# High parts of the weight steps on GpSimd: a converting copy in place of a multiplication by one

**Profile.** How to read it: one execution, slowest core, us unless ns; L and a number is a source line. 1 busy time by engine, 2 the same in 40 slices (tenths; PEclk the granted TensorE clock), 3 DMA queues, 4 the chain that set the end, 5 groups by cost and what they waited for, 6 DMA issues and landing times. The chain is left out here.

```text
span 2425.6 us, 38853 instructions
## 1 busy us (share of the span) xinstructions
PE 2351.5 (97%) x16320; PEld 1770.0 (73%) x16320; DVE 1158.1 (48%) x1505; ACT 634.4 (26%) x1124; POOL 1732.2 (71%) x1228
## 2 busy tenths in 40 slices
PE   7999999999999999999999999999999999999999
PEld 5767677777777677777777677777777777777777
DVE  5123345557463675454250232466475547745442
ACT  4222222121221222333241223222122212324321
POOL 3676688668587778777637666877596787888774
PEclk9999999999999999999999999999999999999999
DMA  4623243233233435632445232533232243474223
GB/s 153 189 78 100 79 152 117 75 89 104 81 105 119 127 111 192 218 86 68 140 110 166 79 109 88 157 97 97 67 113 84 84 142 112 133 252 140 79 73 123
DMA packets 163568, 284.18 MB, mean 117 GB/s; under 512 B 28408, under 2 KB 35960, under 8 KB 161856
## 3 DMA queue, kind: packets, MB, share of 16 engines
q1 hardware_dynamic: 108352, 180.93, 26.6%
q10 hardware_dynamic: 55040, 100.77, 12.1%
HBM read 229.97 MB, written 51.64 MB: 116 GB/s over the span
## 5 line engine op out<-in xcount | busy, mean ns | idle before, releaser
L728 POOL TENSOR_SCALAR w_hi<-raw 128x512 fp32r<-128x512 f32 x552 | 903.7, 1637 | 490.8 <-PE ps_proj L769 404.7
L738 POOL TENSOR_TENSOR w_lo<-raw,w_hi 128x512 fp32r<-128x512 f32 (+1 forms) x640 | 832.8, 1302 | 155.0 <-ACT w_hi L1228 99.5
L769 PE MATMUL ps_proj<-h_hi,w_hi 128*128 128x512 f32 (+1 forms) x1760 | 734.8, 418 | 8.0 <-ACT stage L1218 5.0
L769 PE MATMUL ps_proj<-h_lo,w_hi 128*128 128x512 f32 (+1 forms) x1760 | 690.0, 392 | 0.0
L769 PE MATMUL ps_proj<-h_hi,w_lo 128*128 128x512 f32 x1728 | 676.9, 392 | 0.0
L769 PEld LDWEIGHTS ps_proj<-h_hi,w_hi 128*128 128x128 f32 (+1 forms) x1760 | 330.3, 188 | 112.4 <-issue 26.3
L769 PEld LDWEIGHTS ps_proj<-h_lo,w_hi 128*128 128x128 f32 (+1 forms) x1760 | 330.2, 188 | 74.1
L769 PEld LDWEIGHTS ps_proj<-h_hi,w_lo 128*128 128x128 f32 x1728 | 326.3, 189 | 68.7 <-issue 11.1
L784 PE MATMUL ps_proj<-w_hi,h_hi 128*128 128x512 f32 x448 | 184.6, 412 | 9.6 <-DVE arena L1644 9.2
L784 PE MATMUL ps_proj<-w_hi,h_lo 128*128 128x512 f32 x448 | 176.3, 393 | 0.0
L784 PE MATMUL ps_proj<-w_lo,h_hi 128*128 128x512 f32 x448 | 175.8, 392 | 0.0
(11 more groups left out here) (347 smaller groups left out, 3160.0 us busy)
## 6 DMA issues: line engine op xcount, KB each, us to landing
raw<-in_w_in_dram SPq DMA_DIRECT2D x480, 256.0 KB, 2.7
raw<-in_w_out_dram SPq DMA_DIRECT2D x128, 256.0 KB, 3.0
projected<-stage ACTq DMA_DIRECT2D x116, 256.0 KB, 2.8
arena<-projected ACTq DMA_DIRECT2D x90, 256.0 KB, 3.1
out_dram<-arena ACTq DMA_DIRECT2D x7, 1024.0 KB, 4.8
gated_hi<-arena ACTq DMA_DIRECT2D x24, 256.0 KB, 2.7
gated_lo<-arena ACTq DMA_DIRECT2D x24, 256.0 KB, 3.2
h_hi<-gated_hi SPq DMA_DIRECT2D x8, 768.0 KB, 12.9
```

What stands on the lines that cost most here:

```text
L728: nc.gpsimd.tensor_scalar(hi, src, 1.0, None, ALU.mult).then_inc(s_hi_split, 1)
L738: nc.gpsimd.tensor_tensor(lo, src, hi.bitcast(F32), ALU.subtract).then_inc(s_raw_split, 1)
L769: last = mm(ps_proj[rows, m, :], lhsT, rhs, start=(k == 0 and j == 0), stop=(k == KT - 1 and j == len(products) - 1))
```

**Starting point.**

| what | value |
|---|---|
| time, median of three runs | 2431.85 us (2427.43 to 2432.5) |
| profiled execution, its own time | 2427.41 us |
| its span in the profile | 2425.6 us |
| TensorE matmul, busy | 2351.5 us (97%) |
| GpSimd, busy | 1732.2 us (71%) |
| VectorE, busy | 1158.1 us (48%) |
| ScalarE, busy | 634.4 us (26%) |
| granted TensorE clock, mean | 0.993 of full |

**Reference program.**

```python
for l in range(DEPTH):                       # DEPTH = 2
    h = rms_norm(x, norm_g[l])
    p = h @ w_in[l]                          # 2048 x N_IN
    z, p_rw, p_ml, p_mla, p_da = _split(p, IN_WIDTHS)
    ...                                      # RWKV-7, mLSTM, MLA, differential attention
    y = concat(beta_A*A, beta_B*B, beta_C*C, beta_D*D) * silu(z)
    x = x + y @ w_out[l]                     # 2048 x 2048
```

**Change tried.** One instruction on GpSimd is replaced, at the same place, with the same input, output, wait and signal: a tensor_scalar that multiplies by 1.0 becomes a tensor_copy. Both read float32 and write fp32r, 128x512. It runs 552 times in an execution.

```diff
                         if HI_FIRST <= n < HI_LAST:
-                            nc.gpsimd.tensor_scalar(hi, src, 1.0, None, ALU.mult).then_inc(s_hi_split, 1)
+                            nc.gpsimd.tensor_copy(hi, src).then_inc(s_hi_split, 1)
                             pool.wait_ge(s_hi_split, of * (HI_LAST - HI_FIRST) + n - HI_FIRST + 1)
```

**Effect.** Run time went up by 0.55%.

The kernel after takes 2444.18 us (median, 2442.04 to 2445.86); the kernel before, run beside it, 2432.18 us. The ratio is 1.0055 (95% interval 1.0041 to 1.007): slower by 0.55%, some 12 us. The profiled executions differ by 17.2 us in span.

What follows compares the result with a forecast made beforehand. The prediction took TensorE, busy 97% of the span, as the bound. At most 3.1 us saved directly, plus perhaps 1 to 4 us through VectorE, led to 2429 us, between 2419 and 2440, with 0.56 for within 0.2%.

Steps and rivals of the forecast that it cites:

- TensorE is the bound: Whole kernel: TensorE is busy for 97% of the span, going from one projection matmul to the next where the change acts.
- it hardly waits for GpSimd: TensorE's waits for GpSimd's subtraction: 2.7 and 0.4 us in the whole run, so at most 3.1 us to gain directly.
- the copy would be cheaper than the multiplication: GpSimd's 552 high-part instructions: a copy takes 0.7 to 1.2 us against 1637 ns, saving some 240 to 500 us busy time.
- its waits for TensorE ahead of the high part: GpSimd before the high part: nearly all busy time saved becomes longer waiting for TensorE's buffers, 404.7 and 73.5 us before.
- the one on VectorE: VectorE may run faster beside a less busy GpSimd, giving 1 to 4 us more.
- the largest wait for VectorE: TensorE's largest wait for VectorE, 9.2 us, taken as the reason a faster VectorE matters by only 1 to 4 us.
- The route to a slower time that was named: GpSimd's copy uses a slower routine, about 2.6 us; its step becomes 3.9 us against TensorE's 2.72; chance of slower 0.14.
- Its 2490 us: Kernel time if the copy takes about 2.6 us, GpSimd's 490.8 us idle is used up and TensorE waits in dense stretches.

**Why the prediction was wrong.**

The prediction was no change, 2429 us between 2419 and 2440; measured were 2444.18 us, 0.55% slower.

- That TensorE is the bound, and that it hardly waits for GpSimd, held: this wait went from 3.1 to 1.8 us.
- That the copy would be cheaper than the multiplication held: 702 ns, at the lower end of the estimate of 0.7 to 1.2 us (1637 ns before). GpSimd lost 467 us of busy time, within the estimate of 240 to 500 us, and its waits for TensorE ahead of the high part grew from 478.2 to 953.6 us, as said.
- The step that failed is the one on VectorE: that it would run faster beside a less busy GpSimd and give 1 to 4 us. It lost. Its busy time rose from 1158.1 to 1172.0 us, and TensorE's wait for the end of VectorE's chain in the RWKV mixer from 4.4 to 11.3 us. The prediction looked at the largest wait for VectorE, 9.2 us; that one did fall, to 6.2 us. With all copies kept and GpSimd slowed to about its old pace, VectorE was busy 1126.3 us and the kernel 3.9 us faster than before, so a gain of that size was there at the old pace, which the copy does not keep.
- The route to a slower time that was named, a copy of about 2.6 us, did not come; the slower time came by another route. Its 2490 us does not follow from the terms given: 530 us less 490.8 us of idle time is some 39 us, which would give about 2470 us.

The main cause: GpSimd's subtraction with two inputs holds VectorE's instructions with two SBUF inputs, which then take 1.66 us in place of 0.69 us. With the multiplication GpSimd needed 3.44 us for a step in the dense RWKV stretches and ran on its lead of buffers; with the copy it keeps up with TensorE at 2.72 us. The time saved was of no use to VectorE: the multiplication held it in its first part only, and VectorE's instruction was done some 0.33 us before the multiplication ended (all 19 held ones in the eight RWKV chains). So the same subtractions come closer together just while VectorE works on the chain that TensorE waits for, and each chain grew from some 10.5 us to 10.8 to 12.7 us. With the multiplication put back in the RWKV steps alone the kernel took 2431.31 us; with the copy in those steps alone 2444.79 us; with the subtraction replaced by a second copy, so that the low parts are not made, 2397.32 us and chains of 8.2 to 8.6 us. With all copies kept and GpSimd slowed to about the old pace, by setting one column of a tile to zero five times a step, it took 2425.95 us, against 2429.83 us for the kernel before. It is the pace of the subtractions, not the copy, that costs.

How much of the loss is TensorE's clock is open. Of 17.2 us more span in the profiled executions, 10.5 us are idle time of TensorE and 6.7 us busy time of the same matmuls, with 51.1 us at 1.2 GHz where there were 34.7. The idle time follows the chains: 74.1 us before, 84.6 us after, 76.6 us with the multiplication put back in the RWKV steps alone, 83.7 us with the copy in those steps alone. The busy time does not: with the multiplication put back there it is 2357.6 us in the profiled execution, against 2358.2 us after and 2351.5 us before, though the chains are short again. A wait of 3.05 us for a chain was followed by 3.4 us at the lower level, where the same wait was 1.7 us before and the clock stayed up. But a wait for VectorE in the mLSTM mixer of the second layer is 2.75 us before and 2.77 us after, and only after is it followed by the lower level, for 6.8 us.

The Trainium skill, in "SBUF — State Buffer", section "Who interferes with whom", says that a VectorE instruction with two SBUF inputs contends with a GpSimd instruction that reads SBUF; its section "Summary: rules for kernel authors" says that the second one to issue is blocked entirely until the first has finished. For the subtraction and the copy the trace agrees nearly to the end of the first: VectorE's instruction, 0.69 us alone, takes 1.66 us against a subtraction and 0.98 us beside a copy, and ends about 0.55 us after either. For the multiplication it does not: VectorE's instruction ends 0.33 us before it.

The prediction took a shorter busy time for less of this. But the subtractions stayed as many as they were, and what counts is how many of them fall into a chain that is waited for. The rows were there before the change: VectorE's instructions of 0.69, 0.98 and 1.67 us stood beside GpSimd's in the timeline, and the multiplication's two commonest lengths, 1.49 and 1.93 us, were signs that it was being held too.

**What to carry to other kernels.**

When an engine that shares something with another gets faster, ask when its remaining instructions will now run, not only how long it is busy: here GpSimd lost 467 us of work and VectorE's deciding chains became up to 2 us longer each. Look in the timeline for instructions of one form with several lengths (0.69, 0.98, 1.66 us); they show what holds what, and which of GpSimd's instructions to keep away from a chain that TensorE waits for. An engine that runs ahead into buffers need not be best at its fastest: here the slower step of 3.44 us gave 2425.95 us and the step of 2.72 us 2444.18 us.

**What the hardware showed that was not expected.**

- A tile of 4 bytes a partition, declared ahead of the weight parts and all tiles behind them, made the matmuls start 0.233 us apart in place of 0.227 us, and the kernel took 2445.82 us (1.006 of the kernel before, run beside it); with that tile behind all others and nothing else changed it took 2425.95 us (0.9977). Which of the moved tiles matters was not tried.
- A small instruction is held as well, to the end of the subtraction: VectorE's copy of 128x8, which has one input, takes 1.14 us when it starts during a subtraction (1912.30 to 1913.44, the subtraction to 1913.41), and 0.17 us in the chain shown where the subtraction is left out.
- Beside GpSimd's multiplication by one VectorE is held only in the first part: in the eight chains of the kernel before, each of the 19 held instructions ended 0.33 to 0.34 us before the multiplication, while the 21 held by a subtraction ended 0.55 us after it.
- On GpSimd a float32 to fp32r copy of 128x512 takes 0.61 us unhindered, a multiplication by one 1.49 us, and the two-input subtraction 1.29 us.
